# Index projection and filter network of a hybrid two-block model, one NeuronCore

### What is the reference?

```python
# index projection: 4 query heads of 64, and one key head of 64
q_idx, k_idx, w_idx = split(h @ w_in)[...]          # h: 16 meta + 1024 tokens
s_h = relu(einsum('bqhd,bkd->bhqk', q_idx, k_idx) * 64 ** -0.5)
s_idx = einsum('bqhk,bqh->bqk', s_h, w_idx * 4 ** -0.5)   # then top 256 keys

# filter network: three layers of 64, then filters and their spectra
for k, w in enumerate((w_in, w_hid[0], w_hid[1])):
    hdn = sin(freq[k] * (hdn @ w + b[k]))           # (1024, 33) -> (1024, 64)
hf, hb = (hdn @ w_out) * exp(-t * deltas)
spec = rfft(concat([hf[:1] + hb[:1], hf[1:], 0, hb[:0:-1]]))
```

### Which lines change?

The index projection has no stage of its own any more: its six half products are issued by TensorE in the last two rounds of the spectra stage (two in round 6, two in round 7, two behind the last group), into the banks that the token products had used. The weights are loaded once the last token tile is through, and what was reloaded in the removed stage is loaded in the scores stage. Layers 0 and 1 of the network put the two halves of positions one above the other on 128 partitions, with weights that hold the two copies as diagonal blocks, so that each of them is one product, one reduction and one sine. The decays' exponentials follow the sines, the second half's weight sums move from round 0 to later rounds, the token tiles move earlier, and the latents are scaled in round 6. Loads are issued in another order.

```diff
-    AT_START = {0: 0, 1: 2, 2: 4, 3: 5, 4: 6, 5: 7, 6: 8}
-    AT_MIDDLE = {0: 1, 1: 3}
+    AT_START = {1: 3, 2: 4, 3: 5, 4: 6, 5: 7}
+    AT_MIDDLE = {0: 2, 5: 8}
+    INDEX_START, INDEX_MIDDLE, INDEX_END = {6: [0], 7: [2]}, {6: [1], 7: [3]}, [4, 5]
...
+    LAYERS = [(0, 0), (1, 0), (2, 0), (2, 1)]
...
         # sync
+            sp.dma_start(w_c, dram["w_ckv"]).then_inc(tokens_in[0], 16)
             load_h(0)
+            for k in range(8):
+                sp.dma_start(wi_tiles[k], dram["w_i"][:, k, :]).then_inc(tokens_in[k // 4], 16)
+            load_bias(0)
...
+                    if part and k == 5:
+                        sp.wait_ge(i_mm, 9)
+                        load_index(0)
+                        load_index(1)
...
         # vector
+            for n, (layer, j) in enumerate(LAYERS):
+                reduce_args(n, layer, j)
+                if layer == 0:
+                    sum_weights(0)
                 if layer == 1:
-                    sum_weights(0)
-            rest_of_weights(0)
+                    rest_of_weights(0)
...
+            take_latent(0)
...
-                if k == 0:
-                    sum_weights(1)
+                if k == 2:
                     rest_of_weights(1)
-                if k == 7:
-                    norm_latents()
+                if k == 6:
+                    latent_scales()
...
+                if k == 1:
+                    sum_weights(1)
+                if k == 6:
+                    norm_latents()
...
         # scalar
+            for n, (layer, j) in enumerate(LAYERS):
+                cols = slice(j * HALF, (j + 1) * HALF)
+                if n == 1:
+                    round_weights(0)
+                act.wait_ge(reduced, n + 1)
+                a((h_raw if layer == 2 else hdn[layer])[:, cols], red[:, cols], ACT.Sin).then_inc(sined, 1)
+                if layer == 2:
+                    act.wait_ge(sined, n + 1)
+                    a(hid[:, cols], h_raw[:, cols], ACT.Copy).then_inc(hid_rounded, 1)
             act.wait_ge(delta_in, 16)
             for q in range(4):
                 last = decays(q)
             last.then_inc(decay_ready, 1)
+            copy_values(0)
+            copy_values(1)
...
         # tensor
+            def index_product(u):
+                m, j = u // 2, u % 2
+                if u >= 2:
+                    pe.wait_ge(idx_ev, u - 1)
+                else:
+                    pe.wait_ge(i_ev if u else c_ev, 9)
+                pe.wait_ge(idx_in[m % 2], 16 * (m // 2 + 1))
+                for k in range(8):
+                    last = mm(K.bank(6 + j), w_idx[m % 2][:, k * P:(k + 1) * P],
+                              hT[:, k, META + j * HALF:META + (j + 1) * HALF], start=(k == 0), stop=(k == 7))
+                last.then_inc(idx_mm, 1)
...
+            network(0)
+            network(1)
+            token_products(0, range(2))
+            network(2)
+            network(3)
+            token_products(0, range(2, 8))
             for q in range(4):
                 hidden_out(0, q)
+            token_products(1)
             for k in range(8):
                 if k in AT_START:
                     token_products(AT_START[k])
+                for u in INDEX_START.get(k, []):
+                    index_product(u)
...
+                if k in AT_MIDDLE:
+                    token_products(AT_MIDDLE[k])
                 if k < 7:
                     hidden_out(k + 1, 2)
                     hidden_out(k + 1, 3)
                 else:
                     turn_latents()
-                if k in AT_MIDDLE:
-                    token_products(AT_MIDDLE[k])
+                for u in INDEX_MIDDLE.get(k, []):
+                    index_product(u)
                 for n, p, comp in groups_of(k, 1):
                     group(k, n, p, comp)
+            for u in INDEX_END:
+                index_product(u)
...
-STAGES = [stage_spectra_tokens, stage_index_projection, stage_index_scores, stage_features, stage_hgrn,
+STAGES = [stage_spectra_tokens, stage_index_scores, stage_features, stage_hgrn,
```

More of the change, by code:

```diff
@@ L479, in stage_spectra_tokens @@
     bias = [K.view(43904 + HALF * n, HALF) for n in range(2)]
-    hdn = [K.view(18048 + 1024 * n, 1024) for n in range(2)]
+    hdn = [K.view(18048 + HALF * n, HALF) for n in range(2)]
     arg, turns, red = (K.view(20096 + 1024 * n, 1024) for n in range(3))
-    pos = K.view(23168, 1024)
-    mw = K.view(24192, 256)
+    pos = K.view(23168, HALF)
+    mw = K.view(23680, 3 * P)
     h_raw = K.view(26240, L)
     wi_tiles = [K.view(44928 + 512 * k, 512) for k in range(8)]
-    cT = K.view(44928, E)
+    cT = K.view(32640, E)
     w_c = K.view(49024, 8 * 132).rearrange("p (k n) -> p k n", k=8)
@@ L491, in stage_spectra_tokens @@
     cN = K.view(51104, 9 * P).rearrange("p (t c) -> p t c", t=9)
-    wi = K.view(52256, 36).rearrange("p (t h) -> p t h", t=9)
+    w_idx = [K.view(44928 + 1024 * n, 1024) for n in range(2)]
+    K.qk_idx = K.view(QK, 3 * L).rearrange("p (m n) -> p m n", m=3)
+    wi = K.wi = K.view(52256, 36).rearrange("p (t h) -> p t h", t=9)
     junk, ssq, rstd = K.view(52292, P), K.view(52420, 9), K.view(52429, 9)
@@ L499, in stage_spectra_tokens @@
     bias_in = [S(f"skip_terms_loaded{n}") for n in range(2)]
-    h_in, tokens_in = [S(f"tokens_input_loaded{n}") for n in range(3)], S("tokens_weights")
+    h_in = [S(f"tokens_input_loaded{n}") for n in range(3)]
+    tokens_in = [S(f"tokens_weights{n}") for n in range(2)]
+    idx_in = [S(f"index_weights_loaded{n}") for n in range(2)]
+    idx_mm, idx_ev = S("index_products"), S("index_banks_emptied")
     dve_c = Count(K, "spectra_dve")
@@ L521, in stage_spectra_tokens @@
               for part, groups in enumerate((EVEN_PART[s], ODD_PART[s])) for p, comp in groups]
-    AT_START = {0: 0, 1: 2, 2: 4, 3: 5, 4: 6, 5: 7, 6: 8}
-    AT_MIDDLE = {0: 1, 1: 3}
+    AT_START = {1: 3, 2: 4, 3: 5, 4: 6, 5: 7}
+    AT_MIDDLE = {0: 2, 5: 8}
+    INDEX_START, INDEX_MIDDLE, INDEX_END = {6: [0], 7: [2]}, {6: [1], 7: [3]}, [4, 5]
+    VALUES_STORED = {r: [t for t in range(9) if t % 2 == r] for r in range(2)}
     CHUNKS = [(0, 272), (272, 656), (656, E)]
     done = [[1 + max(n for n, g in enumerate(GROUPS) if g[:2] == (k, part)) for part in range(2)] for k in range(8)]
+    LAYERS = [(0, 0), (1, 0), (2, 0), (2, 1)]
     TWO_PI = 2 * np.pi
@@ L543, in load_bias @@
                 sp.dma_start(bias[k // 2 % 2][0:1, :], dram["hy_bias"][:, at:at + HALF]).then_inc(bias_in[k // 2 % 2], 16)
[L545 to L548, removed]
+            for dst, src in [(K.vec, dram["vec"]), (pos[0:66, :], dram["pos"]), (mw[0:66, 0:P], dram["filt_w_in"]),
+                             (mw[:, P:2 * P], dram["filt_w_hid"][0, :, :]),
+                             (mw[:, 2 * P:3 * P], dram["filt_w_hid"][1, :, :])]:
                 sp.dma_start(dst, src).then_inc(params, 16)
@@ L552, in _ @@
                 sp.dma_start(w_fb[64 * e:64 * e + 64, 0, :, :, :], dram["filt_w_out"][:, 0, :, :, :]).then_inc(w_in[0], 16)
[L553 to L556, removed]
             def load_h(n):
@@ L579, in store_values, with load_index @@
                 sp.dma_start(dram["vN"][0:n, t, :], vN_slot[t % 2][0:n, :]).then_inc(v_out[t % 2], 16)
+            def load_index(m):
+                if m == 2:
+                    sp.wait_ge(idx_mm, 2)
+                sp.dma_start(w_idx[m % 2], dram["w_idx"][m, :, :]).then_inc(idx_in[m % 2], 16)
+            store_values(0)
+            store_values(1)
             for k, (o, h, s) in enumerate(ORDER):
@@ L583, in _ @@
                     store_values(AT_START[k])
+                if k == 7:
+                    load_index(2)
                 if k in (2, 4):
@@ L589, in _ @@
                         store_values(AT_MIDDLE[k])
+                    if part and k == 5:
+                        sp.wait_ge(i_mm, 9)
+                        load_index(0)
+                        load_index(1)
                     if k == 7 and part:
                         sp.wait_ge(normed, 9)
-                        sp.dma_start(dram["wi"][:, 1:9, :], wi[:, 1:9, :]).then_inc(latents_out, 16)
                         sp.dma_start(dram["cN"][0:META, 0, :], cN[0:META, 0, :]).then_inc(latents_out, 16)
@@ L604, in _ @@
                 sp.wait_ge(v_out[r], 16 * len(range(r, 9, 2)))
-            sp.wait_ge(latents_out, 16 * 4)
+            sp.wait_ge(latents_out, 16 * 3)
         @block.vector
@@ L611, in _ @@
             link(v.memset(K.ones, 1.0))
-            dve.wait_ge(params, 16 * 6)
+            dve.wait_ge(params, 16 * 5)
             def sum_weights(h):
@@ L632, in take_latent, with latent_scales @@
                                             ssq[0:n, t:t + 1]))
-            def norm_latents():
+            def latent_scales():
                 dve.wait_ge(loads, 32)
@@ L638, in norm_latents @@
                     .then_inc(meansq, 1)
+            def norm_latents():
                 dve.wait_ge(root, 1)
@@ L645, in norm_latents, with reduce_args @@
```

(110 more changed lines are left out.)

### What did one profiled run look like?

The page is one execution under the profiler, slowest core; times in us unless marked ns, Lnnn a source line. Parts: engine busy times, 40 slices in busy tenths (PEclk is TensorE's granted clock), DMA queues, the critical chain, the costliest instruction groups (busy, mean ns, idle before and its releaser), DMA issues. The chain is left out here.

```text
span 2951.1 us, 30727 instructions
## 1 busy us (share of the span) xinstructions
PE 2662.7 (90%) x11185; PEld 1833.4 (62%) x11185; DVE 1943.6 (66%) x3165; ACT 917.9 (31%) x1649; POOL 833.7 (28%) x619
## 2 busy tenths in 40 slices
PE   5999789968599978799999999999999997999967
PEld 1444345457356556577787899987788884444456
DVE  6677369998676578665841777774764425887553
ACT  2121131101344332446434555554432220111132
POOL 0000000023021156676632222116632221233235
PEclk9999899989799989899999999999999998999988
DMA  5122300110100044245746221305321123111043
GB/s 166 61 79 82 130 23 29 36 37 1 57 1 1 1 178 150 67 140 182 274 157 218 79 79 40 86 15 164 122 79 43 44 78 153 47 61 61 29 178 107
DMA packets 101231, 260.78 MB, mean 88 GB/s; under 512 B 9939, under 2 KB 29083, under 8 KB 96480
## 3 DMA queue, kind: packets, MB, share of 16 engines
q1 hardware_dynamic: 101088, 258.90, 26.0%
HBM read 197.91 MB, written 60.96 MB: 88 GB/s over the span
## 5 line engine op out<-in xcount | busy, mean ns | idle before, releaser
L313 PE MATMUL psum<-part,part 128*128 128x512 f32 (+1 forms) x1984 | 765.2, 386 | 60.5 <-POOL part L1688 28.3
L314 PE MATMUL psum<-part,part 128*128 128x512 f32 (+1 forms) x1984 | 743.5, 375 | 0.0
L315 PE MATMUL psum<-part,part 128*128 128x512 f32 (+1 forms) x1984 | 741.3, 374 | 0.0
L1688 POOL TENSOR_TENSOR part<-arena,part 128x512 fp32r<-128x512 f32 (+1 forms) x298 | 428.9, 1449 | 679.3 <-ACT part L1682 678.8
L313 PEld LDWEIGHTS psum<-part,part 128*128 128x128 f32 x1984 | 378.9, 191 | 148.6 <-POOL part L1688 50.2
L314 PEld LDWEIGHTS psum<-part,part 128*128 128x128 f32 x1984 | 379.7, 191 | 70.1 <-issue 2.7
L315 PEld LDWEIGHTS psum<-part,part 128*128 128x128 f32 x1984 | 378.6, 191 | 71.8
L1682 ACT ACTIVATE part<-arena 128x512 fp32r<-128x512 f32 (+1 forms) x298 | 181.7, 620 | 346.8 <-PE psum L315 231.0
L221 PE MATMUL psum<-arena 128*128 128x512 f32 (+1 forms) x672 | 232.8, 506 | 18.0 <-DMA arena<-in_w_f 9.9
L1219 POOL TENSOR_TENSOR arena<-arena 128x256 f32<-128x256 f32 x56 | 39.4, 705 | 666.5 <-PE psum L1232 666.5
L221 PEld LDWEIGHTS psum<-arena 128*128 128x128 f32 x672 | 114.5, 193 | 137.0 <-issue 128.1
(11 more groups left out here) (325 smaller groups left out, 4148.7 us busy)
## 6 DMA issues: line engine op xcount, KB each, us to landing
arena<-in_ada_w SPq DMA_DIRECT2D x24, 1024.0 KB, 6.1
arena<-in_w_hy SPq DMA_DIRECT2D x40, 512.0 KB, 3.3
scratch_spec<-arena SPq DMA_DIRECT2D x68, 256.0 KB, 2.0
arena<-scratch_spec SPq DMA_DIRECT2D x12, 1024.0 KB, 5.2
arena<-in_w_gate SPq DMA_DIRECT2D x16, 512.0 KB, 4.2
arena<-in_w_out SPq DMA_DIRECT2D x16, 512.0 KB, 3.9
arena<-in_w_mgate SPq DMA_DIRECT2D x16, 512.0 KB, 3.5
arena<-in_w_mout SPq DMA_DIRECT2D x16, 512.0 KB, 3.9
```

The source lines that it names most:

```text
L313: nc.tensor.matmul(acc, a_hi, b_hi, start=start, stop=False)
L314: nc.tensor.matmul(acc, a_hi, b_lo, start=False, stop=False)
L315: return nc.tensor.matmul(acc, a_lo, b_hi, start=False, stop=stop)
L1688: self.K.nc.gpsimd.tensor_tensor(self.lo[s][:, c], self.raw[s][:, c], self.hi[s][:, c].bitcast(F32), ALU.subtract).then_inc(self.split, 1)
```

### How long did it take before?

| what | value |
|---|---|
| time, median of 3 | 2954.44 us (2953.98 to 2956.29) |
| profiled execution, own time | 2952.93 us |
| its span | 2951.1 us |
| TensorE matmul (PE) busy | 2662.7 us, 90% |
| VectorE (DVE) busy | 1943.6 us, 66% |
| ScalarE (ACT) busy | 917.9 us, 31% |
| mean granted TensorE clock | 0.953 of full speed |

### What was predicted before the run?

It took the filter network's matmul, reduction and sine chain to bind until about 43 us, then TensorE in the spectra stage. Gains of 24 + 20 + 4 = 48 us gave 2906 us, range 2892 to 2920 us.

### What happened to the run time?

Change in run time: -1.4%.

| | before | changed |
|---|---|---|
| time, median of 4 | 2955.36 us (2953.98 to 2957.19) | 2913.72 us (2908.62 to 2915.48) |
| ratio to before, 95% interval | | 0.9856 (0.9839 to 0.9873) |
| profiled execution, own time | 2952.93 us | 2908.62 us |
| its span | 2951.1 us | 2906.7 us |

What follows compares the result with a forecast made beforehand.

Steps and rivals of the forecast that it cites:

- The sum at the end: From the last rounds of the spectra stage to the scores: 8 + 12 + 4 = 24 us gained.
- the boundary that falls away: Ahead of the index products: 8.1 us of idle time goes; the boundary to the scores remains.
- a wait of TensorE in the last round: Last spectra round: TensorE's 11.9 us wait for VectorE's folds should vanish, with latent scaling and a half product in round 6.
- slower matmuls: Behind the last round's wait: matmuls taking 8.55 us should come nearer the other groups' pace, counted as 4 us.
- The front: Filter network and first rounds: about 20 us from earlier work plus some 4 us from filled waits, 24 us in the sum.
- the first filter product: At the front, with two of six reductions of about 4.3 us gone: moves from 43.6 to about 34 us.
- the first spectrum group: Round 0: moves from 70.9 to about 59 us, since the second weight sums no longer stand ahead of the fold.
- 4 us of waits filled: Rounds 0 and 1: the token tiles now fill waits, worth some 4 us more.
- the prediction's 8.6 us: Token tile 1, which stood in round 0, is done by the first group, about 8.6 us by the value products.
- the second half's weight sums: Round 0: they no longer stand ahead of the fold, part of the first group's move from 70.9 to about 59 us.
- The strongest way to the other side: Denser spectra stage: long lower TensorE clock, matmuls up to twice as long, time near 2990 us; chance of slower 0.03.

### Why was the prediction right, and where it fell short?

The prediction was 2906 us, a gain of 48 us; measured were 2913.72 us, a gain of 41.6 us with a ratio of 0.9856 (0.9839 to 0.9873). **The main cause is that TensorE's index products now stand where TensorE had waited for VectorE, without a stage boundary of their own: with the projection alone put back into its own stage the kernel took 2940.6 us, 27 us more, some 25 us of it, by the starts in the trace, from the projection.** The rest is the shorter front: 24 us by the start of round 2, of which some 7 us were given back behind it.

**The sum at the end, 24 us: the size held, but the prediction did not see what the products have to fill.** It took 8 us from the boundary that falls away, 12 us from a wait of TensorE in the last round, and 4 us from slower matmuls. From the second groups of round 6 to the scores the gain was 25 us. For the end of the wait it named the scaling of the latents, moved to round 6, and a half product put there, without a share for either. The scaling alone, put into the kernel before, gave 10 us: TensorE's wait of 11.89 us for VectorE fell to 1.23 us. In the changed kernel it does not do that by itself: without the products in rounds 6 and 7 TensorE waited 7.1 us in round 6 and 2.8 us in round 7 for VectorE. The last token tile has left round 6 there; in the kernel before, with the scaling moved and the tile still in round 6, the wait in that round was 0.77 us. That the tile makes the difference is likely, but no run put it back alone. With all six index products kept in the stage, but issued behind the last group, the two waits were back, the granted clock was 0.85 there instead of 1.00, and the next common stage started 18 us later, 17 of them from that place alone. So more than half of what the projection's move is worth is the place of the products. The other 8 us, which only the run with a stage of its own lost on top, are the boundary, as the prediction had it. With the scaling back in round 7 and the products where the change put them, TensorE waited 5.0 us, and the time was 9 us longer (10 us by the ratios): both parts are needed.

The Trainium skill (Perfetto Trace Analysis, section Optimization Strategy) says that a kernel whose most-contended engine changes over time may gain from interleaving these regimes. The traces agree: the projection, TensorE's alone, gained 17 of some 25 us by standing where VectorE held TensorE up.

**The front, 24 us: right in its steps, in part by luck in its size.** The prediction had the first filter product at 34 us and the first spectrum group at 59 us, with one more token tile done, and 4 us of waits filled. They came at 33.9 and 61.5 us, from 43.6 and 70.9 us, and by the start of round 2's groups the gain was 24.2 us (161.73 to 137.54 us). It had been larger: the first groups of round 1 came 19.6 us earlier with one more token tile done, some 28 us if the tile counts with the prediction's 8.6 us. Of the waits to be filled, the 3.92 us in round 0 are gone, but the wait in round 1 grew, as told below. With the two saved argument reductions put back as repeats the time rose by 8 us (10 us by the ratios), the first group came 7.4 us later, so the two reductions that stacking saves are a third of it. How the other 16 us divide between the order of exponentials, weight sums and token tiles was not tried.

**The step that failed: what left round 0 was taken as gone.** The prediction counted the second half's weight sums as off the path because they no longer stood ahead of the first fold, and priced nothing for where they went. They went to the end of round 1, where they stand ahead of the multiplications that free TensorE's banks: TensorE's wait for these grew from 1.09 to 3.28 us, with the granted clock at 0.50 behind it, and the sums take 2.3 us. No run moved the sums alone. The rounding that follows them went to the start of round 2 on ScalarE, behind all evacuations of round 1. VectorE stood still for 9.45 us, and TensorE paid 0.6 and 5.7 us of waiting in round 2 and some 2 us at the lower clock: of the 24.2 us, 15.9 were left at round 2's second groups. With the rounding alone moved into the middle of round 1, VectorE's wait and TensorE's two waits in round 2 were gone, those groups started 8.5 us earlier and the next common stage 5.4 us earlier; the whole time was 2908.5 us, with an interval that overlaps that of the changed kernel. The 5.4 us are near the 6.4 us by which the gain fell short.

The Trainium skill (TensorE: Matmul & The Clock Gate, section Architectural detail: the array is 16× 32×32, not 1× 128×128) says that ScalarE's and VectorE's queues are strictly first in, first out. The trace agrees: the rounding's input was ready at 110.3 us, and it ran at 125.58 us, right behind the last evacuation. The long wait of the kernel before began in the same way: the latents' root had its input at about 300 us and ran at 307.67 us, behind round 6's last evacuation at 305.76 us and a table load of 1.28 us, while VectorE stood still for 7.96 us.

**The strongest way to the other side, a lower clock in the denser stage,** did not come: in rounds 6 and 7, filled with products, the granted clock was 1.00. It fell where TensorE waited, in rounds 1 and 2 (0.86 from 100 to 160 us).

### What carries over to other kernels?

Before work is moved into another stage, mark where the engine it needs waits there, and put it into those waits: here the same six products in the same stage were worth 17 to 23 us more in the waits than behind the last group. When a piece of work leaves the critical path, follow each part of it to the place where it lands, on every engine's queue: one rounding instruction of 1.9 us behind the wrong evacuations cost TensorE 8 us in the round where it landed. A gain that two changes share, like the scaling and the products here, is told apart only by runs of each one alone.

### What did the runs show of the hardware?

TensorE's clock did not fall alike behind like waits. In round 3 TensorE waited 1.1 us in each of the six kernels with the changed front. With the weights rounded in round 1, and with the projection in its own stage, some of the filter products behind it went from 0.50 to 0.79 us, and the next 16 records took 9.37 and 9.07 us; in the other four they took 7.13 us. From that wait to the first group of round 4, a stretch with the same instructions, the two took 25.5 us and the four 22.4 us. So 3 us of difference between two executions can be the clock alone, and a single profile does not settle a difference of that size.
